# Router logits taken from the residual rows before their normalization

**Profiler page.** One profiled execution on the slowest core, in us unless ns is written; L12 is line 12 of the kernel. 1 busy time (PEld: TensorE's weight loads), 2 busy tenths in 40 slices (PEclk: granted clock), 3 DMA queues, 4 the chain that ended last, 5 costly groups with the idle time before them and its releaser, 6 DMA issues. The chain is left out here.

```text
span 1988.6 us, 26303 instructions
## 1 busy us (share of the span) xinstructions
PE 1692.6 (85%) x10002; PEld 989.7 (50%) x10003; DVE 815.4 (41%) x1050; ACT 410.5 (21%) x628; POOL 274.9 (14%) x320
## 2 busy tenths in 40 slices
PE   3779999999999989989996648759877939998894
PEld 0258888878877445568885612213222303332332
DVE  5067667632997058853327312102111202221225
ACT  0261123322244246642212200000000000000001
POOL 0000013310054000000003021102111202221110
PEclk9989999999999899999997579969887969999997
DMA  9957788832223330023204659989999999999946
GB/s 403 421 209 310 304 320 342 321 139 93 98 85 114 140 127 1 1 117 119 103 1 169 254 209 399 396 316 398 400 396 400 392 344 373 395 387 396 400 183 253
DMA packets 149131, 508.50 MB, mean 256 GB/s; under 512 B 11920, under 2 KB 11936, under 8 KB 114896
## 3 DMA queue, kind: packets, MB, share of 16 engines
q1 hardware_dynamic: 134096, 448.34, 58.3%
q10 hardware_dynamic: 5088, 35.71, 4.8%
q0 software_dynamic: 9888, 23.64, 3.3%
HBM read 485.07 MB, written 31.74 MB: 260 GB/s over the span
## 5 line engine op out<-in xcount | busy, mean ns | idle before, releaser
L886 PE MATMUL banks<-arena 128*32 128x512 f32 x3072 | 378.2, 641 | 126.5 <-DMA arena<-in_w_up 124.4
L886 PEld LDWEIGHTS banks<-arena 128*32 128x32 f32 x3072 | 98.4, 114 | 359.9 <-issue 357.0
L638 PE MATMUL banks<-lat_high,in_high 128*128 128x512 f32 x576 | 230.6, 400 | 19.8 <-DVE in_low L1207 10.3
L639 PE MATMUL banks<-lat_low,in_high 128*128 128x512 f32 x576 | 227.8, 396 | 0.0
L643 PE MATMUL banks<-lat_high,in_low 128*128 128x512 f32 x576 | 227.2, 394 | 0.0
L1548 DVE COPY arena<-banks 128x512 f32<-128x512 f32 x48 | 33.3, 693 | 448.5 <-PE banks L886 448.5
L907 PE MATMUL banks<-arena 128*32 128x512 f32 x1568 | 180.2, 599 | 1.8 <-DVE arena L1562 1.1
L1207 DVE TENSOR_TENSOR in_low<-arena,in_high 128x2048 fp32r<-128x2048 f32 x36 | 82.9, 2304 | 180.6 <-ACT in_high L984 180.6
L1235 DVE SCALAR_TENSOR_TENSOR arena<-arena 128x2048 f32<-128x2048 f32 x60 | 141.9, 2365 | 5.5 <-DMA arena<-in_w_mod 3.4
L638 PEld LDWEIGHTS banks<-lat_high,in_high 128*128 128x128 f32 x576 | 109.7, 190 | 40.9 <-DVE in_low L1207 12.3
L643 PEld LDWEIGHTS banks<-lat_high,in_low 128*128 128x128 f32 x576 | 109.4, 190 | 24.1
(11 more groups left out here) (293 smaller groups left out, 2170.1 us busy)
## 6 DMA issues: line engine op xcount, KB each, us to landing
arena<-in_w_mod SPq DMA_DIRECT2D x96, 1024.0 KB, 8.5
arena<-in_w_down SPq DMA_DIRECT2D x88, 1024.0 KB, 14.4
arena<-in_w_gate SPq DMA_DIRECT2D x88, 1024.0 KB, 14.8
arena<-in_w_up SPq DMA_DIRECT2D x88, 1024.0 KB, 15.0
arena<-in_w_in ACTq DMA_DIRECT2D x34, 1024.0 KB, 4.8
arena<-in_w_out SPq DMA_DIRECT2D x16, 1024.0 KB, 5.1
arena<-expert_rows SPq DMA_DIRECT2D x16, 512.0 KB, 10.4
arena<-in_x SPq DMA_DIRECT2D x4, 1024.0 KB, 10.3
```

The costliest lines, as they stand in the source:

```text
L638: nc.tensor.matmul(bank[u][:, :], hi, xh, start=first, stop=False)
L639: nc.tensor.matmul(bank[u][:, :], hi, xl, start=False, stop=False)
L886: mm = nc.tensor.matmul(bank[2][i * B:(i + 1) * B, :], xgT[:, k, :], WGU[s][:, c, n, kk * DE:(kk + 1) * DE], start=(k < 2), stop=(k >= KD ...
```

**Timings so far.**

| | before |
|---|---|
| median of 3 runs | 1985.81 us |
| the profiled execution's own time | 1990.45 us |
| its span | 1988.6 us |
| TensorE busy | 1692.6 us, 85% |
| VectorE busy | 815.4 us, 41% |
| ScalarE busy | 410.5 us, 21% |
| GpSimd busy | 274.9 us, 14% |
| mean granted TensorE clock | 0.915 |

**Task.**

```python
def _layernorm(x):
    mu = xf.mean(-1, keepdims=True)
    var = jnp.square(xf - mu).mean(-1, keepdims=True)
    return (xf - mu) * lax.rsqrt(var + LN_EPS)

xl = _ln_affine(ALPHA * xl + mod_l[2] * mix_l, ln_a_g, ln_a_b)     # residual rows (X1)
hl = _layernorm(xl) * (1.0 + mod_l[4]) + mod_l[3]                  # input of router and experts
p_g = softmax(hl @ w_rg + b_rg);  wg, gidx = top_k(p_g, 1)
logit_e = (hl @ w_re + b_re).reshape(N, N_GROUPS, EXPERTS_PER_GROUP)
we, eidx = top_k(softmax(logit_e[arange(N), gidx]), 2)
y_l = experts(hl, ...)                                             # silu(h Wg) * (h Wu) @ Wd
xl = _ln_affine(ALPHA * xl + mod_l[5] * y_l, ln_f_g, ln_f_b)
```

**Patch.** The transposes read X1 itself instead of XH and start when a tile of X1 is written. The product of the unnormalized rows with `wr` is multiplied by the inverse root of each row, and the negative product of mean and root times the column sums of `wr` is added. TensorE makes the column sums once, with a matrix of ones. ScalarE's normalizing pass of a tile stands behind the four copies of that tile, and its scaling of X1 by ALPHA is gone: X1 is stored unscaled, and the identity of the last stage is scaled by ALPHA instead.

```diff
@@ sync @@
             for t in range(TS):
-                sp.wait_ge(x1_scaled, t + 1)
+                sp.wait_ge(x1_ready, t + 1)
                 sp.dma_start(x1_dram[t * P:(t + 1) * P, :], X1[:, t, :]).then_inc(x1_out, 16)
@@ tensor @@
             pe.wait_ge(wr_scaled, 1)
+            pe.wait_ge(shift_copied, 1)
+            for k in range(KD):
+                mm = nc.tensor.matmul(bank[3][:, 64:64 + NG + NE], ones, wr[:, k, :], start=(k == 0), stop=(k == KD - 1))
+            mm.then_inc(shift_out, 1)
             for n in range(4 * TS):
...
                 if q == 0:
-                    pe.wait_ge(xh_ready, t + 1)
+                    pe.wait_ge(x1_ready, t + 1)
                 for i in range(4):
-                    mm = nc.tensor.transpose(bank[(0, 1, 6, 7)[n % 4]][:, i * P:(i + 1) * P], XH[:, t, (4 * q + i) * P:(4 * q + i + 1) * P], ident)
+                    mm = nc.tensor.transpose(bank[(0, 1, 6, 7)[n % 4]][:, i * P:(i + 1) * P], X1[:, t, (4 * q + i) * P:(4 * q + i + 1) * P], ident)
...
-            weighed(0, ident, X1b[:, 0, :], True)
-            weighed(1, ident, X1b[:, 1, :], True)
+            weighed(0, alpha_ident, X1b[:, 0, :], True)
+            weighed(1, alpha_ident, X1b[:, 1, :], True)
@@ scalar @@
+            act.wait_ge(shift_out, 2)
+            nc.scalar.copy(w_sum, bank[3][:, 64:64 + NG + NE]).then_inc(shift_copied, 1)
             for t in range(TS):
-                act.wait_ge(x_rstd_ready, t + 1)
-                nc.scalar.activation(XH[:, t, :], X1[:, t, :], ACT.Identity, bias=nmean[:, t, :], scale=rstd2[:, t, :]).then_inc(xh_ready, 1)
-                act.wait_ge(xh_ready, t + 1)
-                nc.scalar.activation(X1[:, t, :], X1[:, t, :], ACT.Copy, scale=ALPHA).then_inc(x1_scaled, 1)
                 for q in range(4):
                     n = 4 * t + q
                     act.wait_ge(h_out, n + 1)
                     nc.scalar.copy(h2[:, n % 4, :], bank[(0, 1, 6, 7)[n % 4]][:, :]).then_inc(h_evac, 1)
+                act.wait_ge(x_rstd_ready, t + 1)
+                nc.scalar.activation(XH[:, t, :], X1[:, t, :], ACT.Identity, bias=nmean[:, t, :], scale=rstd2[:, t, :]).then_inc(xh_ready, 1)
@@ vector @@
-                after(v.scalar_tensor_tensor(X1[:, t, :], Z[:, t, :], rstd[:, t, :], lna_b[:, 1, :], ALU.mult, ALU.add))
+                v.scalar_tensor_tensor(X1[:, t, :], Z[:, t, :], rstd[:, t, :], lna_b[:, 1, :], ALU.mult, ALU.add).then_inc(x1_ready, 1)
+                dve.wait_ge(x1_ready, t + 1)
...
+            dve.wait_ge(lgb_ready, 1)
+            dve.wait_ge(shift_copied, 2)
+            dve.wait_ge(x_rstd_ready, TS)
+            row = lambda ap: ap.rearrange("p (o n) -> p o n", o=1)
+            after(v.tensor_tensor(lg_add, bc(nmean, P, TS, NG + NE), bc(row(w_sum), P, TS, NG + NE), ALU.mult))
+            after(v.tensor_tensor(lg_add, lg_add, bc(row(lgb), P, TS, NG + NE), ALU.add))
             dve.wait_ge(logits_out, 1)
-            after(v.tensor_tensor(lg, bank[2][:, 0:TS * (NG + NE)].rearrange("p (t n) -> p t n", t=TS), bc(br, P, TS, NG + NE), ALU.add))
+            after(v.tensor_tensor(lg, bank[2][:, 0:TS * (NG + NE)].rearrange("p (t n) -> p t n", t=TS), bc(rstd2, P, TS, NG + NE), ALU.mult))
+            after(v.tensor_tensor(lg, lg, lg_add, ALU.add))
...
-                o = v.tensor_scalar_mul(diag0[:, t, :], ident, wtok[:, t, 0:1])
-            o.then_inc(diag_ready, 1)
+                v.tensor_scalar_mul(diag0[:, t, :], ident, wtok[:, t, 0:1])
+            v.tensor_scalar_mul(alpha_ident, ident, ALPHA).then_inc(diag_ready, 1)
```

More of the change, by code:

```diff
@@ L188, in build @@
         lgb = at(rt + 0.625, NG + NE)
+        w_sum = at(rt + 0.8, NG + NE)
+        lg_add = at(rt + 12.625, TS, NG + NE)
         gl = at(rt + 1, TS, NG)
@@ L263, in build @@
         sq = at(148, D)
+        alpha_ident = at(146.5, P)
         zsum_f, zneg, zvar, zroot = (at(146 + i / 16, TS, 1) for i in range(4))
@@ L385, in build @@
         diag_ready = sem("diag_ready")
-        x1_scaled = sem("x1_scaled")
+        x1_ready = sem("x1_ready")
         z_begun = sem("z_begun")
@@ L847, in _ @@
             mm.then_inc(counts_out, 1)
-            pe.wait_ge(shift_copied, 1)
+            pe.wait_ge(shift_copied, 2)
             for t in range(TS):
@@ L943, in _ @@
                     pe.wait_ge(z_summed, t - 1)
-                    weighed(t, ident, X1b[:, t, :], True)
+                    weighed(t, alpha_ident, X1b[:, t, :], True)
                 pe.wait_ge(token_rows_in[t], 16 + 64)
@@ L1388, in _ @@
             after(v.tensor_copy(vali, cst("val")))
+            dve.wait_ge(lgb_ready, 1)
[4 more added lines that the diff above has]
+            after(v.tensor_tensor(lg_add, lg_add, bc(row(lgb), P, TS, NG + NE), ALU.add))
             dve.wait_ge(logits_out, 1)
-            dve.wait_ge(lgb_ready, 1)
-            br = lgb.rearrange("p (o n) -> p o n", o=1)
-            after(v.tensor_tensor(lg, bank[2][:, 0:TS * (NG + NE)].rearrange("p (t n) -> p t n", t=TS), bc(br, P, TS, NG + NE), ALU.add))
+            after(v.tensor_tensor(lg, bank[2][:, 0:TS * (NG + NE)].rearrange("p (t n) -> p t n", t=TS), bc(rstd2, P, TS, NG + NE), ALU.mult))
+            after(v.tensor_tensor(lg, lg, lg_add, ALU.add))
             after(v.tensor_reduce(r1, lg[:, :, 0:NG], axis=AX.X, op=ALU.max))
```

**Estimate beforehand.** The prediction took TensorE's transposes and logits to set the pace in the router stage, shifting everything behind them. It summed 10.3 + 4.7 - 0.35 = 14.6 us of gain, giving 1971.3 us, range 1960 to 1975.

**Outcome.** Run time went down by 0.55%.

Over 7 runs of each, the changed kernel takes 1976.85 us (1975.71 to 1984.75) against 1987.86 us of the kernel before (1983.89 to 1995.5). The ratio is 0.9945, 95% interval 0.9928 to 0.9962: faster by 11 us, with 7.6 to 14.3 us inside the interval. 1971.3 us were forecast, 1960 to 1975.

The account below looks back on a forecast made before the run.

Parts of the forecast that it names:

- The start: Router stage: the first transpose can start about 1068.4 instead of 1078.64, right after the first residual tile's write, 10.3 us earlier.
- The changes of tile: Router stage, later tiles: 4.7 us beyond 16 steps, mostly waits for each tile's normalizing pass, go away.
- The new order of ScalarE: Later tiles of the router stage: the normalizing pass now runs after the copies, removing most of 4.7 us of waiting.
- The scaling pass: Scaling of X1 by ALPHA, moved into the last stage's identity: the scaled identity was said to cost nothing.
- The extra VectorE operation: Behind the logits: one more small operation on VectorE costs about 0.35 us.
- the transfers: Ahead of the first gather: 13 us of near silence on DMA, so shifting the transfers should cost nothing.
- The clock: TensorE in the router stage: it fell to 0.50 while idle before and was expected to fall again early.
- The other branch: Router stage at full clock: tile arrivals at 7.6 us bound it, gain near 26 us, about 1960 us.
- More blocks in the expert loop: Rounding moves tokens between experts, adding three blocks at about 12 us each, near 2007 us; slower by over 0.2%: 0.04.

**Why the prediction was right in its main cause and wrong in one term and its range.**

The kernel became 11 us faster, 1976.85 us, because TensorE starts the router's transposes 10.2 us sooner after the first residual tile is written. Forecast were a gain of 14.6 us and 1971.3 us, with an upper end of 1975, which the measured time passed by 1.85. In what follows, the stage is the stretch from the end of that tile's write to VectorE's read of the logits: 54.23 us before, 40.94 after. Each tile is transposed in four steps of 2.45 us.

- **The start, 10.3 us.** Right, and the main cause. The distance from the first tile to the first transpose fell from 10.30 to 0.06 us. With the transposes made to wait again for root and mean, that distance was 8.18 us, the stage took 48.94 us, 8.0 more than in the changed kernel, and the kernel took 1985.36 us, 0.9977 of the kernel before (the changed kernel 0.9945).
- **The changes of tile, 4.7 us.** This step failed in size. The prediction took everything above 16 steps of 2.45 us for waits that the new order of ScalarE, the normalizing pass behind the copies, removes. Only 3.05 us went: 1.4 at each of two changes of tile and 0.3 at the first. The other 1.65 us belong to the filling and draining of the pipeline, and part of them is a wait that the prediction had ruled out, since tiles arrive every 7.6 us and work on one takes 9.8: TensorE transposes two steps ahead of the logits, so it asks for the second tile after only 6.8 us of work on the first, and found it 0.9 us later.
- **The new order of ScalarE.** The prediction named it for the later tiles only. The start depends on it as well: with the normalizing pass put back ahead of the copies, transposes of three steps ran early, yet the stage took 48.02 us, 7.1 more than in the changed kernel, and the kernel took 1985.58 us, 0.9987 of the kernel before (0.9971 to 1.0003), because the copies stood in the queue behind a pass that waited for the root.
- **The scaling pass.** ScalarE's scaling of the residual rows, which the change removes, was given no term in the sum, rightly: with it kept, the stage took 40.93 instead of 40.94 us and the kernel 1976.43 us.
- **The extra VectorE operation, 0.35 us, and the transfers, nothing.** Right: the table's first scatter came 12.28 us earlier where the read of the logits came 12.63 us earlier, and the first gather 12.22 us.
- **The clock.** The forecast that it falls again was right, its reading not. The prediction tied the fall to idle time; in the changed kernel it fell at about 1066.6, while TensorE was busy with the column sums (1063.10 to 1066.95), and it stayed at 0.50 through 18 us without a gap. The other branch, full clock and 26 us of gain, did not come up. Its mechanism was confirmed: with five multiplications of 256 columns added behind the column sums and one in each step, the clock held 1.00, the tiles started 7.64 us apart, and the stage took 32.13 us, 22.1 less than before the change. What it would take at full clock without the added work no run shows.
- **More blocks in the expert loop.** Did not happen: 3072 instructions of the gate and up projections in both, and a loop of 761.4 against 761.8 us.
- **The range.** The mis-sized term alone would have left the time inside it: with 3.05 in place of 4.7 the same sum gives about 13 us of gain and 1973 us. In the profiled pair the stage, less the extra operation, did gain 54.23 - 40.94 - 0.35 = 12.9 us. Of these 10.8 us reached the span: 0.7 us went in the time ahead of the stage and 1.8 us behind the loop, and the loop gave 0.4 back. None of these is shown to be the change: in the seven traces, those of the two kernels and of five variants of the changed one, the first residual tile was written between 1065.0 and 1069.0 us, the loop took 757.4 to 764.0 us and the part behind it 57.7 to 60.4 us, with nearly the same code there. Another 2.05 us of the miss lie in the kernel before: the forecast was taken off 1985.81 us, the median of three runs that lay within 2.1 us, while the median of seven is 1987.86, with a spread from 1983.89 to 1995.5. An upper end 3.7 us above the centre had no room for the term and this spread together.

**What to carry to other kernels.**

Where a nonlinear pass stands between data and a product that is linear in it, the product can start on the raw data and be mended by small terms later; what it earned here is the latency ahead of the first step, and only because the pass also moved behind the product's own work in the queue of the engine that both need. Before everything above the steady cadence is booked as removable waits, split it by tile: compare the start of each tile and leave filling and draining where they are. Where a stretch is busy throughout at half clock, ask which producer would bound it at full clock, since that is the other end of the range.

**What the runs showed of the hardware.**

- A busy TensorE need not have its full clock. With transposes of 128 columns and multiplications of 36 the granted clock stayed at 0.50 (1.2 GHz) through 18.00 of 18.00 us busy; with one float32 multiplication of 256 columns added to each step it held 1.00 (2.4 GHz) with 16.29 of 18.00 us busy. Adding work shortened the stage from 40.94 to 32.13 us. No run separates the transposes from the narrow multiplications. The Trainium skill, in "TensorE: Matmul & The Clock Gate", section "What's actually happening", says that the throttled state is the default and that activity releases it. The runs with wide work agree: there the clock had risen from 0.50 to 1.00 before the first transpose, ahead of which five of the added multiplications stand. In the changed kernel the stage stayed at 0.50 though its busy time had no gap.
- Narrow work can be followed by a release all the same. With the normalizing pass put back ahead of the copies, TensorE ran column sums and then twelve transposes back to back from 1061.00 to 1070.51, at 0.50 until the clock rose to 1.00 at about 1070.2; it fell back at about 1073.6 while TensorE was idle. Where the transposes waited for the root instead, the same column sums alone were followed by no rise (0.50 from 1069 to 1076).
- A float32 multiplication shows as two instructions and costs both: with 512 columns at full clock 2 x 0.43 = 0.86 us of a step of 2.19 us; with 256 columns a step took 1.77 us (1074.11 to 1075.88 in that run's timeline), 0.42 us or half of 0.86 less.
